# Summing the probabilities of six key steps, in place of four, ahead of each ones product of attention B

### Which function is being tuned?

```python
def one(qs):
    a, b = qs
    p1 = jax.nn.softmax(jnp.einsum('bqhd,bkhd->bhqk', a, k1).astype(jnp.float32) * scale, axis=-1)
    p2 = jax.nn.softmax(jnp.einsum('bqhd,bkhd->bhqk', b, k2).astype(jnp.float32) * scale, axis=-1)
    p = p1 - lam * p2
    return jnp.einsum('bhqk,bkhe->bqhe', p.astype(v.dtype), v)
```

### What was edited?

One constant is changed. Groups of B jobs with 512 queries hold six steps, where they held four; a job of twelve steps then has two groups in place of three.

```diff
-SUM_SLOTS, SUM_LAG = 2, 2
+SUM_SLOTS, SUM_LAG = 3, 2
```

### What did one profiled run look like?

One profiled execution on the slowest core, in us unless ns is written; L12 is line 12 of the kernel. 1 busy time (PEld: TensorE's weight loads), 2 busy tenths in 40 slices (PEclk: granted clock), 3 DMA queues, 4 the chain that ended last, 5 costly groups with the idle time before them and its releaser, 6 DMA issues. The chain is left out here.

```text
span 3936.8 us, 48158 instructions
## 1 busy us (share of the span) xinstructions
PE 3707.9 (94%) x19404; PEld 2804.4 (71%) x19404; DVE 2061.6 (52%) x3224; ACT 837.0 (21%) x1330; POOL 1119.6 (28%) x710
## 2 busy tenths in 40 slices
PE   6899889998999999999989988999899999999998
PEld 4788444554888888888868854445478888888886
DVE  5221545665476666665572244556546555555555
ACT  3111344443210000000031114444412000000003
POOL 0010467672211111111131126777422111111113
PEclk8999799999999999999989979999899999999998
DMA  6754241435022122112215443134241111111111
GB/s 224 235 176 126 61 94 56 129 110 176 26 86 65 49 75 75 63 51 75 66 53 175 141 129 70 50 82 136 86 167 33 43 33 33 43 43 37 35 36 54
DMA packets 264799, 344.00 MB, mean 87 GB/s; under 512 B 66314, under 2 KB 192684, under 8 KB 264448
## 3 DMA queue, kind: packets, MB, share of 16 engines
q1 hardware_dynamic: 244160, 335.92, 27.7%
q10 hardware_dynamic: 20416, 4.98, 0.6%
HBM read 273.67 MB, written 72.16 MB: 88 GB/s over the span
## 5 line engine op out<-in xcount | busy, mean ns | idle before, releaser
L2206 PE MATMUL bank<-h_hi,w_hi 128*128 128x512 f32 (+1 forms) x2496 | 907.4, 364 | 19.6 <-issue 14.7
L2208 PE MATMUL bank<-h_hi,w_lo 128*128 128x512 f32 (+1 forms) x2496 | 887.7, 356 | 0.0
L2207 PE MATMUL bank<-h_lo,w_hi 128*128 128x512 f32 (+1 forms) x2496 | 887.4, 356 | 0.0
L2024 DVE SCALAR_TENSOR_TENSOR xT<-bank,mods,xT 128x512 f32<-128x512 f32 (+1 forms) x816 | 534.0, 660 | 271.8 <-PE bank L2208 259.7
L2206 PE MATMUL bank<-m_hi,w_hi 128*128 128x512 f32 (+1 forms) x1536 | 555.8, 362 | 16.9 <-DVE xT L2024 16.7
L2208 PE MATMUL bank<-m_hi,w_lo 128*128 128x512 f32 (+1 forms) x1536 | 549.9, 358 | 0.0
L2207 PE MATMUL bank<-m_lo,w_hi 128*128 128x512 f32 (+1 forms) x1536 | 549.6, 358 | 0.0
L2206 PEld LDWEIGHTS bank<-h_hi,w_hi 128*128 128x128 f32 x2496 | 474.4, 190 | 102.3 <-issue 33.5
L2207 PEld LDWEIGHTS bank<-h_lo,w_hi 128*128 128x128 f32 x2496 | 474.5, 190 | 73.5 <-issue 7.7
L2208 PEld LDWEIGHTS bank<-h_hi,w_lo 128*128 128x128 f32 x2496 | 474.0, 190 | 67.1
L1895 DVE TENSOR_REDUCE mp<-bank 128x1 f32<-128x512 f32 (+1 forms) x576 | 351.7, 656 | 303.1 <-PE bank L2317 297.0
(11 more groups left out here) (200 smaller groups left out, 4476.0 us busy)
## 6 DMA issues: line engine op xcount, KB each, us to landing
stage<-in_w_mlp SPq DMA_DIRECT2D x64, 1024.0 KB, 5.2
nx_w<-in_w_ada SPq DMA_DIRECT2D x16, 1536.0 KB, 9.5
stage<-in_w_in SPq DMA_DIRECT2D x18, 1024.0 KB, 6.4
ada_h<-in_w_ada SPq DMA_DIRECT2D x16, 1024.0 KB, 7.9
rope_t<-in_k_rope SPq DMA_DIRECT2D x28, 512.0 KB, 4.5
k<-s_kB SPq DMA_DIRECT2D x48, 224.0 KB
rden<-s_rden SPq DMA_DIRECT2D x32, 320.0 KB, 4.3
ada_w<-in_w_ada SPq DMA_DIRECT2D x4, 2048.0 KB
```

The source lines that it names most:

```text
L2024: dve.scalar_tensor_tensor(out=x, in0=bank[:, bk, :n], scalar=mods[l][:, gate + k, cd:cd + 1], in1=x, op0=ALU.mult, op1=ALU.add).then_inc( ...
L2206: x = pe.matmul(out, a_hi, b_hi, start=first, stop=False)
L2207: pe.matmul(out, a_hi, b_lo, start=False, stop=False)
L2208: return x, pe.matmul(out, a_lo, b_hi, start=False, stop=last)
```

### What were the times without the change?

| what | value |
| --- | --- |
| time, median of 3 runs (lowest to highest) | 3934.47 us (3933.16 to 3939.53) |
| the profiled execution's own time | 3938.17 us |
| its span | 3936.8 us |
| TensorE matmul busy | 3707.9 us (94%) |
| VectorE busy | 2061.6 us (52%) |
| GpSimd busy | 1119.6 us (28%) |
| ScalarE busy | 837.0 us (21%) |

### Faster or slower?

The kernel needs nearly the same time, 0.33% less.

| | before | after |
| --- | --- | --- |
| time, median of 6 runs each (lowest to highest) | 3932.7 us (3925.05 to 3939.53) | 3919.53 us (3917.28 to 3921.29) |
| the profiled execution's own time | 3938.17 us | 3921.29 us |
| its span | 3936.8 us | 3920.0 us |
| TensorE matmuls: busy, number | 3707.9 us, 19404 | 3686.6 us, 19340 |
| GpSimd: busy, number | 1119.6 us, 710 | 1160.5 us, 726 |

The kernel became faster by 13.2 us; the ratio is 0.9967, with a 95% interval from 0.9954 to 0.9979. The 64 matmul records that are gone are the sixteen ones products (four records each), and the sixteen instructions that GpSimd gained are the adds. The two profiled executions lie 16.9 us apart; the six runs of before alone spread over 14.5 us, so what a single pair of traces shows is not all due to the change.

The account below looks back on a forecast made before the run. The prediction took TensorE's queue to bound the B jobs: sixteen ones products at 0.82 us leave it, 13.1 us, less 2 us for losses, a gain of 11 us, so 3934.5 - 11 = 3923.5 us, range 3917.5 to 3933 us.

Parts of the forecast that it names:

- What bounds the B jobs: In the B jobs TensorE is the bound, busy for 29.30 and 28.40 of 30 us; GpSimd for 23.69 and 25.92.
- The price of a ones product: In TensorE's queue, a slot with one lasts 5.02 us, without 4.20: 0.82 us each, 13.1 us for sixteen.
- The sixteen adds on GpSimd are hidden: Sixteen adds at 2.37 us, 38 us in all, come to GpSimd; nearly all were expected to stay hidden.
- The 2 us taken off for both losses: 2 us off the gain: a ones product falling into a transfer wait, and GpSimd's multiplies by the reciprocals in between.
- The sum: Over the whole kernel, a gain of 11 us, from 3934.5 to 3923.5 us.
- The way to the other side: GpSimd falls behind at the multiplies, ScalarE and TensorE wait, half of 38 us shows: 3940.5 us; chance of slower 0.08.

### Why was the prediction right in its sum, and where its terms were off?

The cause of the gain is that sixteen ones products left TensorE's queue, in a stretch where TensorE is busy almost without a gap. This was shown from both sides. With the first ones product of each long job made twice in the changed kernel, so that only TensorE's work was put back, the time was 3931.63 us, ratio 0.9997 (0.9988 to 1.0006) to the kernel before. With the middle product of each long job left out of the kernel before, and GpSimd's work as it was, the time was 3913.6 us, ratio 0.9950 (0.9937 to 0.9962). The change itself has 0.9967 (0.9954 to 0.9979), 13.2 us.

**What bounds the B jobs.** The prediction took TensorE's queue as the bound, since it was busy for 29.30 and 28.40 of 30 us. That held: a typical long job went from 29.89 to 29.01 us, and with nine adds in place of ten, and the middle product left out, it took 29.00 us.

**The price of a ones product.** The prediction read 0.82 us from the difference of two slots (5.02 and 4.20 us). Made twice, the product costs 0.86 us, so sixteen are 13.8 us and not 13.1 us. The reading was 5% low; the same two slots of the changed kernel give 0.85 us (5.02 and 4.17 us).

**The sixteen adds on GpSimd are hidden.** Nearly right. They add 38 us of work; GpSimd's busy time rose by 40.9 us while the whole kernel lost 13.2 us. They show in one job of each layer, where the multiply and addition of a finished head pair (5.9 us, and in layer 1 2.14 us of waiting for its reciprocals) stand among them: TensorE's ones product had to wait for the sum, by 1.0 us in layer 1 and 0.3 us in layer 2. This job took 31.08 and 30.45 us, against 29.89 and 29.91 us with nine adds and the middle product left out. That is 1.7 us in all.

**The 2 us taken off for both losses.** The prediction took them off for a ones product that falls into a wait for a transfer anyway, and for the multiplies on GpSimd. The multiplies alone come to the 1.7 us above. In the profiled pair the job in which TensorE waits for keys and queries to be loaded did not gain either: it took 38.99 and 39.74 us, against 38.86 and 38.83 us before, though one product was gone. But that product did not fall into the wait: it had stood behind it. In layer 1 the wait ended at 524.79 us before, and the product started at 530.87 us; the third line is the end of the same wait in the changed kernel.

```profile
524.79 1.22 PE L2317 MATMUL bank<-k,q 96*128 96x512 f32 x2 [7.61 <-DMA k<-s_kB]
...
530.87 1.02 PE L2404 MATMUL bank<-acc,ones_sq 128*64 128x512 f32 x4
...
521.73 1.22 PE L2317 MATMUL bank<-k,q 96*128 96x512 f32 x2 [8.32 <-DMA k<-s_kB]
```

Two other things took the gain. The wait was longer, 8.3 us where it was 7.6 us in layer 1, and 8.8 us where it was 7.8 us in layer 2. And TensorE ran longer at its lower clock behind the wait. These are the 8 us from the end of the wait, layers 1 and 2 before, then layers 1 and 2 after; the number after GpSimd's count is the granted clock as a share of full speed:

```profile
524.80:532.80 8.00, 8.00 (x24) 4.27 (x25) 3.02 (x5) 1.94 (x2) 4.65 (x2) 0.69 0.34 77
2443.60:2451.60 8.00, 8.00 (x25) 4.37 (x26) 3.27 (x6) 1.94 (x2) 4.65 (x2) 0.72 0.32 73
521.70:529.70 8.00, 7.97 (x22) 4.44 (x23) 3.54 (x6) 2.19 (x3) 4.61 (x2) 0.65 0.28 64
2436.10:2444.10 8.00, 8.00 (x22) 4.30 (x22) 3.32 (x6) 1.98 (x3) 4.66 (x2) 0.62 0.22 50
```

A mean clock lower by 0.04 and 0.10 over 8 us is worth 0.3 and 0.8 us. With the longer waits that makes 1.0 and 1.8 us, which is what the job lacks of the 0.86 us expected in each layer. It is not shown that the change did this. With the first product made twice, the waits were 7.4 and 7.7 us, about as before, and the job still took 39.76 and 40.09 us, at a mean clock of 0.55 and 0.53 in those 8 us. With nine adds and the middle product left out it took 38.99 and 39.61 us, and with all twelve steps in one group 40.15 and 38.22 us. So the losses in this pair of traces come to about 4.5 us, of which the 1.7 us on GpSimd's side are put down to the change and 2.8 us are of a job that takes from 38.2 to 40.2 us in the ten layers of the five kernels' traces, and not in the order of their ones products.

**The sum.** The prediction gave 11 us, and 13.2 us were measured, within an interval of 8.3 to 18.1 us (0.9954 and 0.9979 of 3932.7 us). By the jobs of the profiled pair the gain is 13.8 - 4.5 = 9.3 us, or 12.1 us without the loss of the job that waits for its loads. Both lie in the interval; what makes the rest isn't settled. That the forecast came so near is in part luck: the price of a product made its gain 0.7 us too small, the 2 us were up to 2.5 us too little, which cancels in part, and the interval is ten us wide. One fall of the clock less, told of below, is 1.6 us of the difference between the two traces, and from the last copy of attention's outputs to the end, where all the kernels of this study have the same code, the five profiled executions take from 1112.9 to 1116.3 us.

**The way to the other side.** The prediction named a GpSimd that falls so far behind that half of its extra 38 us shows, for 3940.5 us. It is the right danger at the wrong distance. With all twelve steps in one group (eleven adds and one product in a job) the time was 3913.84 us: sixteen more products gone brought some 6 to 9 us and not 13.8 us (the intervals of the two kernels just overlap), ScalarE began to wait for tiles that were not yet added, and one job in each layer took 3.8 to 3.9 us longer than with ten adds.

Still open: whether the extra adds cost more than the 1.7 us seen in the traces. The changed kernel and the one with the middle product left out differ by 0.17% in time, and their intervals overlap. Open too is whether the 2.8 us lost in the job that waits for its loads have to do with the change.

### What carries over to other kernels?

When the engine with the fullest queue makes a small product per group, making the groups larger takes whole products out of that queue; price it by the distance between two such products issued back to back, here 0.86 us, and not by a single difference of slots. Compare the other engine's work per group with the group's time, and add whatever else stands in its queue: five adds in three slots fitted (11.8 us in 13.4), and the only place that showed was the one where 5.9 us of multiply and addition came between. Don't read such a gain in a job that holds a long wait for a transfer: here the same job took from 38.2 to 40.2 us in ten layers, and not in the order of the work left out, as the length of the wait and the time at the lower clock behind it moved.

### What did the hardware show that was not expected?

TensorE's granted clock fell to its lower level for some 3.4 us in the last long B job of a layer, in some executions and not in others. The place is the same each time: just before, TensorE waits 0.8 us for ScalarE to copy a row of maxima. It waits as long there in the executions without a fall. In the kernel after, the busy time by stretch (the number after POOL's count is the granted clock) has it in layer 1 and not in layer 2:

```profile
675.00:680.00 5.00, 4.21 (x15) 1.34 (x14) 1.21 (x6) 3.12 (x4) 4.56 (x3) 0.75 0.01 2
2589.30:2594.30 5.00, 4.22 (x20) 1.69 (x18) 1.56 (x5) 3.02 (x5) 4.57 (x3) 1.00 0.00 0
```

TensorE is busy for the same 4.2 of 5 us in both, with 15 matmuls in the first and 20 in the second; inside the first, the clock is at the lower of its two levels (1.2 and 2.4 GHz) for part of the time, so the mean is 0.75 (in the 5 us behind it, 0.91). Together that is 3.4 us at the lower level. The job took 30.10 us with the fall and 28.44 us without, so one such event is worth 1.6 to 1.7 us. The kernel before had it in both layers of its profiled execution, the kernels with a product left out, with one made twice and with one group of twelve in neither. This is a reason not to read a difference of 1 or 2 us from a single pair of traces.
